# A two-block float32 mixer kernel: four small inputs moved behind the first weight units, an early table load, and a last row update done tile by tile

## The edit

In the first stage ScalarE asks only for the identity and the gain columns. It then waits for the identity and runs one tiny copy, whose automatic table load comes with it. The other four inputs are asked for one at a time, each right behind the rounding of one of the first four weight units. In the last stage each row tile has its own sum, root and update as soon as its second half is weighed; the update is cut into two column halves, and each half of each tile has its own store (four stores of 256 KB in place of two of 512 KB). The sum of the two partial sums and the addition of EPS become one instruction.

```diff
@@ SyncE, the end
             for t in range(NT):
-                sp.wait_ge(out_rows, t + 1)
-                sp.dma_start(out[0][t * P:(t + 1) * P, :], h[:, t, :]).then_inc(stored, 16)
-            sp.wait_ge(stored, 16 * NT)
+                for half in range(2):
+                    at = slice(half * BLK, (half + 1) * BLK)
+                    sp.wait_ge(out_rows, 2 * t + half + 1)
+                    sp.dma_start(out[0][t * P:(t + 1) * P, at], h[:, t, at]).then_inc(stored, 16)
+            sp.wait_ge(stored, 16 * 2 * NT)
@@ ScalarE, the start
             act.dma_start(CST[:, 0:P], io["const"][:, 0:P]).then_inc(ident_in, 16)
             act.dma_start(COL[:, :], io["cols"]).then_inc(cols_in, 16)
-            act.dma_start(FST[:, :], io["first"]).then_inc(first_in, 16)
-            act.dma_start(POS[:, :], io["pos"]).then_inc(first_in, 16)
-            act.dma_start(PIN[:, :, :], io["p"][0, 0].rearrange("(t p) n -> p t n", p=P)).then_inc(p_in, 16)
-            act.dma_start(CST[:, P:NCONST], io["const"][:, P:NCONST]).then_inc(const_in, 16)
+            act.wait_ge(ident_in, 16)
+            nc.scalar.activation(EBL[:, 0, :], CST[:, 0:TT], ACT.Copy)
+
+            def late_input(g):
+                if g == 0:
+                    act.dma_start(FST[:, :], io["first"]).then_inc(first_in, 16)
+                elif g == 1:
+                    act.dma_start(POS[:, :], io["pos"]).then_inc(first_in, 16)
+                elif g == 2:
+                    act.dma_start(PIN[:, :, :], io["p"][0, 0].rearrange("(t p) n -> p t n", p=P)).then_inc(p_in, 16)
+                else:
+                    act.dma_start(CST[:, P:NCONST], io["const"][:, P:NCONST]).then_inc(const_in, 16)
...
             for g in range(KC // 2):
                 norm_chunks("mix_norm", 0, [g])
                 hi_unit(g, *STD[g])
+                late_input(g)
@@ VectorE, the end
                     for t in range(NT):
                         V.scalar_tensor_tensor(rows[v][:, t, :], OTMP[v][:, t, :], ORS[:, t:t + 1], rows[v][:, t, :], ALU.mult, ALU.add) \
-                            .then_inc(out_rows if layer else x_new, 1)
+                            .then_inc(x_new, 1)
+
+                def post_tile(t):
+
+                    s, r = OS[:, t:t + 1], ORS[:, t:t + 1]
+                    V.tensor_scalar(s, OSS[:, 0, t, 0:1], OSS[:, 0, t, 1:2], EPS, ALU.add, ALU.add)
+                    drain()
+                    rsqrt(r, s, nt1[:, 0:1])
+                    for half in range(2):
+                        at = slice(half * BLK, (half + 1) * BLK)
+                        V.scalar_tensor_tensor(h[:, t, at], OTMP[0][:, t, at], r, h[:, t, at], ALU.mult, ALU.add).then_inc(out_rows, 1)
...
                 else:
-                    weigh(0, 0, 1)
-                    weigh(0, 1, 1)
-                    post(0)
+                    for t in range(NT):
+                        weigh(0, t, 1)
+                        post_tile(t)
```

## The program it belongs to

```python
# first block, layer 0: the first work of the kernel
hn = rms_norm(h, mix_norm[0])            # h = x, 256 x 1024
z  = hn @ e_w_in[0]                      # 1024 x 2208
q_rope = apply_rope(rms_norm(q[..., MLA_NOPE:], qn_rope), positions)
...
# second block, last layer: the last work of the kernel
out_l = (g_a * br_a + g_b * br_b + g_c * br_c) @ w_out_l     # 1024 x 1024
x = x + gt_l * _rmsnorm(out_l, g_post[l])                    # the output, 256 x 1024
```

## Baseline

| what | value |
|---|---|
| time, median of 3 | 2298.34 us (2298.19 to 2299.2) |
| the profiled execution's own time | 2300.87 us |
| its span | 2299.1 us |
| TensorE busy | 2224.7 us, 97% of the span |
| VectorE busy | 1506.9 us, 66% |
| ScalarE busy | 977.1 us, 42% |
| DMA, mean over the span | 124 GB/s, 285.14 MB in all |
| chain that ended last | TensorE 78%, VectorE 12%, ScalarE 3% |

### Its profile

One profiled execution on the slowest core, in us unless ns is written; L12 is line 12 of the kernel. 1 busy time (PEld: TensorE's weight loads), 2 busy tenths in 40 slices (PEclk: granted clock), 3 DMA queues, 4 the chain that ended last, 5 costly groups with the idle time before them and its releaser, 6 DMA issues.

```text
span 2299.1 us, 34054 instructions
## 1 busy us (share of the span) xinstructions
PE 2224.7 (97%) x13330; PEld 1964.9 (85%) x13330; DVE 1506.9 (66%) x2751; ACT 977.1 (42%) x1627; POOL 34.2 (1%) x37
## 2 busy tenths in 40 slices
PE   8899999999999999999999999999999999999998
PEld 6789988888997999978887888888888989979997
DVE  6879888778988567754346543653565765566665
ACT  5564445565445544432225421223235444344343
POOL 0000000000000010000000000000000100000000
PEclk9899999999999999999999999999999999999999
DMA  5347764526875411112331233333223224425653
GB/s 189 99 135 236 252 229 154 183 77 221 263 236 178 127 47 38 55 50 85 92 81 35 74 112 92 101 94 99 92 68 91 57 64 139 117 68 163 181 177 110
DMA packets 189670, 285.14 MB, mean 124 GB/s; under 512 B 9476, under 2 KB 83332, under 8 KB 189256
## 3 DMA queue, kind: packets, MB, share of 16 engines
q1 hardware_dynamic: 187264, 276.60, 39.2%
q10 hardware_dynamic: 2248, 6.38, 0.8%
HBM read 281.89 MB, written 1.05 MB: 123 GB/s over the span
## 4 chain that ended last, share of the span: by engine, by line
PE 78%; DVE 12%; ACT 3%; DVEq 3%; issue 3%; DMA 1%; ACTq 0%; SPq 0%
PE bank L1965 22%; PE bank L1966 21%; PE bank L1967 21%; DVE WLO L960 3%; PE bank L2417 1%; PE bank L2630 1%; PE bank L2654 1%; ACT WHI L470 1%; DMA RAW<-in_e_w_in 1%; PE bank L2356 1%; PE bank L2452 1%; PE bank L2357 1%; PE bank L2439 1%; PE bank L2362 1%; DVEq L1374 1%
## 5 line engine op out<-in xcount | busy, mean ns | idle before, releaser
L960 DVE TENSOR_TENSOR WLO<-RAW,WHI 128x1024 fp32r<-128x1024 f32 (+2 forms) x500 | 581.8, 1171 | 454.5 <-ACT WHI L470 444.8
L470 ACT ACTIVATE WHI<-RAW 128x1024 fp32r<-128x1024 f32 (+2 forms) x500 | 506.4, 1017 | 848.1 <-PE bank L1967 805.2
L1965 PE MATMUL bank<-ATH,WHI 128*128 128x256 f32 (+1 forms) x2032 | 665.0, 327 | 9.9 <-DVE ARENA L1623 1.8
L1967 PE MATMUL bank<-ATH,WLO 128*128 128x256 f32 (+1 forms) x2032 | 652.3, 321 | 0.0
L1966 PE MATMUL bank<-ATL,WHI 128*128 128x256 f32 (+1 forms) x2032 | 652.3, 321 | 0.0
L1965 PEld LDWEIGHTS bank<-ATH,WHI 128*128 128x128 f32 x2032 | 387.5, 191 | 44.2 <-DVE WLO L960 3.8
L1966 PEld LDWEIGHTS bank<-ATL,WHI 128*128 128x128 f32 x2032 | 387.5, 191 | 28.6 <-issue 0.7
L1967 PEld LDWEIGHTS bank<-ATH,WLO 128*128 128x128 f32 x2032 | 387.3, 191 | 28.4
L1965 PE MATMUL bank<-WHI,ATH 128*128 128x512 f32 (+2 forms) x996 | 358.6, 360 | 12.3 <-DVE WLO L960 9.0
L1966 PE MATMUL bank<-WLO,ATH 128*128 128x512 f32 (+2 forms) x996 | 354.1, 355 | 0.0
L1967 PE MATMUL bank<-WHI,ATL 128*128 128x512 f32 (+2 forms) x996 | 354.0, 355 | 0.0
(11 more groups left out here) (298 smaller groups left out, 2426.0 us busy)
## 6 DMA issues: line engine op xcount, KB each, us to landing
RAW<-in_w_in SPq DMA_DIRECT2D x192, 512.0 KB, 3.7
RAW<-in_w_ff SPq DMA_DIRECT2D x128, 512.0 KB, 4.7
ARENA<-in_w_ada SPq DMA_DIRECT2D x64, 384.0 KB, 4.7
RAW<-in_o_w_in SPq DMA_DIRECT2D x24, 512.0 KB, 3.9
RAW<-in_e_w_in SPq DMA_DIRECT2D x16, 512.0 KB, 5.0
RAW<-in_w_ple_gate SPq DMA_DIRECT2D x16, 512.0 KB, 4.2
RAW<-in_w_br_gla SPq DMA_DIRECT2D x16, 512.0 KB, 3.5
RAW<-in_w_br_attn SPq DMA_DIRECT2D x16, 512.0 KB, 3.5
```

The lines of the kernel that those rows point to most:

```text
L470: nc.scalar.activation(WHI[:, slot, 0:n], RAW[:, slot, 0:n], ACT.Copy).then_inc(hi_split, 1)
L960: V.tensor_tensor(WLO[:, slot, 0:n], RAW[:, slot, 0:n], WHI[:, slot, 0:n], ALU.subtract).then_inc(lo_split, 1)
L1965: mm(o, ah, bh, start=start, stop=False, skip_group_check=free)
L1967: return mm(o, al, bh, start=False, stop=stop, skip_group_check=free)
```

## A guess before measuring

TensorE is busy for 97% of the span, but the change was taken to act only at the two ends, set by other engines. Start 1.5 us plus end 1.8 us made 3.3 us: 2295.0 us, range 2293.0 to 2297.2.

## Timing with the edit

About level: a run takes 0.22% less time than it did.

| | before | after |
|---|---|---|
| median time | 2298.76 us | 2293.29 us |
| lowest to highest | 2297.34 to 2303.16 | 2289.95 to 2299.17 |
| ratio, with its 95% interval | | 0.9978 (0.997 to 0.9987) |
| the profiled execution's own time, and its span | 2300.87, 2299.1 us | 2292.83, 2290.9 us |
| TensorE busy | 2224.7 us | 2216.7 us |

The ratio makes the change worth 5.06 us (0.22% of 2298.76); its interval runs from 3.0 to 6.9 us.

The account below looks back on a forecast made before the run.

Parts of the forecast that it names:

- both gains are fixed amounts at the two ends: Start and end of the kernel: the change acts only there, and its two fixed savings add to 3.3 us.
- the first unit, rounded at 10.22 us, would come near 8.1: Start: with 1.4 MB fewer ahead, ScalarE's wait for the first weight unit ends 2.1 us earlier.
- ScalarE's requests would cost part of what the earlier unit gave: Start: four requests between roundings, 2.5 us in all; what copies don't hide is taken off, leaving 1.5 us (0.8 to 2.2).
- the first unit's landing is all there is to gain: Start: the sum counted only the first weight unit's 2.1 us earlier arrival, passed on through low parts and root.
- the early table load needs no term: Start: the sum of the forecast gave the early table load no time of its own.
- The end, forecast at 1.8 us: After the last weighing: tile 0's root and update leave the path, one small instruction goes, the last store is smaller; 1.8 us.
- its store: End: the last store carries 256 KB instead of 512 KB, taken as 0.3 us of the 3.2 us after the last update.
- its update: End: two updates follow the last root, 2.48 us; tile 0's leaves the path, saving 1.25 us.
- The small instruction: End: one small instruction is removed from the path, about 0.2 us.
- The strongest way to the other side: Both ends: requests hide wholly, tile 1's store shortens by its full half; 2.3 and 2.4 us, 2293.6 us; faster 0.2.

## Looking back

### Why the prediction was right within its range, and which term was too small

The kernel took 2293.29 us against 2298.76, a ratio of 0.9978 (0.997 to 0.9987). Forecast were 2295.0 us, 3.3 us less than before, in a range of 2293.0 to 2297.2, with "within 0.2%" as the likeliest band. The range holds, but the gain of 5.06 us is half as large again as forecast, and lies just beyond the band of 4.6 us. The interval of the gain, 3.0 to 6.9 us, holds the forecast 3.3 us too, so it is the traces and not the times that show the forecast too small. The main cause of the gain is that 1.4 MB of tables and inputs no longer travel ahead of the first weight units. That is worth about 2.6 us of the 5: with the late requests alone the first rounding of `w_uq` came at 47.07 us, against a mean of 49.68 over the kernels with the old requests. The early table load adds about 0.4, and the last tiles' own roots and half-size stores 2.05.

Some words for what follows: a rounding is ScalarE's copy of a weight unit to WHI, a low part is VectorE's subtraction behind it, the root is VectorE's reciprocal root of the first norm, which needs ScalarE's squares of x, and a weighing is VectorE's first instruction on a finished half of a tile at the end. The first unit of the matrix `w_uq` is the 17th to be rounded. Eight kernels were profiled once each: four have the requests where they were, three the whole new start, and one the late requests without the early table load.

**That both gains are fixed amounts at the two ends, and add: right.** With the start part alone the first rounding of `w_uq` came at 46.60 us (49.99 before, 46.43 with the whole change), and the end took 9.12 us as before (9.14). With the end part alone it came at 49.94, and the end took 7.13 us (7.09 with the whole change). The means over the four executions with the old requests and the three with the whole new start differ by 3.0 us; the end is worth 2.05. Together that is 5.05, and the ratio gives 5.06. That the two agree to a hundredth is luck, with an interval of 3.0 to 6.9 us. By their times alone the two parts measured 0.9991 (0.998 to 1.0002) and 0.9993 (0.9984 to 1.0003), which neither shows a gain nor speaks against the sum.

**That the first unit, rounded at 10.22 us, would come near 8.1: right.** It came at 8.00, and over three executions with this start at 8.1 on average. With the old requests it came at 9.9 on average, so that the 2.1 us of the forecast are 1.8. The first 12 us show why (busy us and instructions of each engine, granted clock, DMA share, GB/s), first before, then after:

```profile
0.00:12.00 12.00, 3.91 (x16) 3.14 (x16) 1.81 (x3) 3.90 (x6) 0.72 (x5) 1.00 0.84 303
```

```profile
0.00:12.00 12.00, 5.24 (x23) 4.54 (x24) 3.96 (x6) 6.33 (x11) 0.72 (x5) 1.00 0.86 309
```

The transfers moved no faster, 309 against 303 GB/s, and were as busy, but different bytes came first. Before, ScalarE's four requests (649.5, 1, 256 and 512 KB) and SyncE's units were under way together. The Trainium skill, "DMA: Bandwidth & Descriptors", section "Queues, rings and completion order", says that each DMA engine takes packets in turn from all the queues it has work for. This trace agrees: with ScalarE's requests in flight the first unit landed 2.2 us later than without them, at the same total rate. Which of the four requests carries most of it was not tried.

**That ScalarE's requests would cost part of what the earlier unit gave, and that the first unit's landing is all there is to gain: wrong, and these are the steps that missed.** Of the 2.1 us that the earlier first unit was to give, 0.6 were taken off for four requests, counted at 2.5 us from rows in which they stood back to back with ScalarE idle; what ScalarE waits for behind the first unit stood in the sum at nothing. Between running instructions they took 0.34, 0.34, 0.39 and 0.35 us, beside the copies. Two roundings in a row stand 1.66 us apart (8.00 to 9.67, 9.67 to 11.33), and before, with nothing between, 1.68 (14.85 to 16.53). They cost nothing that can be seen.

The wait that set the root before was not that for the first unit but that for the third. The chain that ended last, and ScalarE's row behind it:

```profile
3.00 11.83 DMA RAW<-in_e_w_in
```

```profile
14.85 1.06 ACT L470 ACTIVATE WHI<-RAW 128x1024 fp32r<-128x1024 f32 x1 [0.71 <-DMA RAW<-in_e_w_in]
```

In all four kernels with the old requests the root follows the rounding of the third unit by 4.84 or 4.85 us (14.85 and 19.69; 14.97 and 19.81; 14.83 and 19.67; 14.67 and 19.52), through the fourth rounding and the squares, whether the first unit was rounded at 9.72 or at 10.22. With the whole new start the third unit is rounded at 11.33 to 11.63 without a wait, and the root follows the first low part by 7.87 us, in which VectorE is hardly ever idle. So the late requests bring the third unit forward by 3.5 us (14.85 to 11.33), more than the first, and that part was in no term.

ScalarE's squares were then done at 16.15, before VectorE's fourth low part ended at 17.03, so VectorE's root waited for ScalarE no more. In the two profiled executions the root moved by 2.74 us: 2.23 from the first low part (11.31 to 9.08), 0.15 from closer low parts behind it, and 0.36 from the wait for the squares that vanished. The averages are 1.8 us at the first low part (11.00 and 9.20), 2.6 at the root (19.67 and 17.07) and 3.0 at the first rounding of `w_uq`. So 0.8 us come from the waits behind the first unit, for the third unit and for the squares; the last 0.4 can't be told from the spread of the loads between, 0.65 us among the starts with the old requests.

**That the early table load needs no term: nearly right.** Alone, behind the old requests, it moved the first chunk copy from 7.68 to 6.51 us and nothing behind it; the root stayed at 19.67. With the late requests it moved the root from 17.43 to 17.02. It matters only after the transfers have been cleared away; each of these figures is from one pair of executions.

**TensorE's clock at the start was no part of the sum, and had none.** Before, its first 13 matmuls of 512 columns started 0.427 us apart, the level of 1.2 GHz, and after 0.23 us apart from the second on, so it looks as if 2.6 us had been won there. But with TensorE kept busy by 14 more transposes in the kernel before, all of them ran 0.23 us apart, and the first rounding of `w_uq` came at 49.45, no earlier than in other executions with the old start (49.34 to 49.99). And with the start part alone they fell back to 0.43 us apart from 11.49 to 14.89 us, and it still came at 46.60. After the change TensorE runs out of work in front of the third set (20 to 30 us; first before, then after):

```profile
20.00:30.00 10.00, 10.00 (x63) 8.91 (x62) 6.60 (x30) 4.45 (x9) 0.00 (x0) 1.00 0.38 115
```

```profile
20.00:30.00 10.00, 7.85 (x58) 6.99 (x58) 5.85 (x18) 4.51 (x8) 0.00 (x0) 1.00 0.59 207
```

It stands idle for 2.15 of these 10 us, so its faster matmuls left it waiting.

**The end, forecast at 1.8 us: right in kind, its store too small, its update too large.** Tile 0 left the path as said. The last update fell from 2.48 to 1.41 us, that is 1.07 and not 1.25, for two halves take 1.41 where one of 1024 columns takes 1.28. The small instruction gave 0.22. The store gave 0.76 (3.19 us from the last update to the end, then 2.43) and not 0.3. A store of 512 KB lands 2.7 us after its issue and one of 256 KB after 2.0, and the first half is asked for while the second is updated. With own roots but whole rows the end took 7.57 us: 1.57 of the 2.05 us come from the own roots, 0.48 from the halves.

**The strongest way to the other side came near in time, and half of it happened.** It was that the requests hide wholly and the store shortens by its full half, 2.3 and 2.4 us, 2293.6 us in all; "faster" had a chance of 0.2. The requests did hide. But the start gave 3.0 us and not 2.3, by the third unit, and the end 2.05 and not 2.4, for the store shortened by 0.76 us. That 4.7 us lie so near 5.05 is in part two errors that cancel.

### What to carry to other kernels

At the start of a kernel that is bound by its first loads, list what is in flight ahead of the first operand that the chain needs, and ask for everything else behind it: here the total rate stayed at 300 GB/s, and only the order of 1.4 MB was worth 2.6 us. Then ask which operand's wait ends last: here it was the third unit's and not the first's, and an earlier first unit alone (9.72 instead of 10.22 us) left the root where it was. The requests of ScalarE cost nothing here beside running instructions, where they had looked like 2.5 us back to back on an idle engine, so take such a price from a place where the engine runs. When a last stage works on several tiles, ask which of them waits for nothing, give it its own root and store early, and leave only the last tile on the path.

### What the runs showed of the hardware that I had not expected

- A request by ScalarE took 0.33 to 0.46 us beside running copies, and 0.44 to 0.86 us in the first 5 us, back to back.
- ScalarE's table load ran ahead of the wait that stands before its copy: at 1.75 us, while the copy waited until 4.61 for the identity. It took 1.28 us, and the next instruction followed 0.02 us behind where its data was there (4.29 + 1.28, then 5.58). The Trainium skill, "ScalarE: Activation LUTs", section "What ACT_TABLE_LOAD costs", has about 1283 ns for the load and about 1380 ns for a drain with each switch of sets. The trace agrees on the first. It shows no time for the second, neither here nor between the load at 24.27 and the sine at 25.57 before, and the measurement decides.
- TensorE's slow stretch at the start came and went between executions whose start is the same code (matmuls of 512 columns 0.43 us apart from 11.49 to 14.89 us with the start part alone, nowhere in these microseconds with the whole change), and the granted clock in the profile didn't always show it. Before, it read 1.00 from 12 to 18 us, where matmuls of 512 columns started 0.427 us apart. The Trainium skill, "TensorE: Matmul & The Clock Gate", section "Wait — 56ns, not 53.3ns?", has 426.7 ns between starts at 1.2 GHz for 512 columns, and the trace agrees. With the start part alone the clock column showed it, 0.76 for the same six microseconds. Read the distance between starts, not the clock alone.
- Executions whose work in the middle is the same drift apart there, between the 17th rounding and the last by up to 3.4 us. Part of it stands at falls of the granted clock: from 1890 to 1945 us it was 0.92 before, from 1886 to 1941 us 0.97 after, and the 390th to the 401st rounding took 45.7 us before and 43.0 after. A change of 0.1% needs fixed distances in the trace; the time alone showed neither part of this one (0.9991 and 0.9993, both with 1 inside the interval).
